# Joining two of the three matmuls of a split-precision projection into one of 512 columns, with a copy and an addition behind it

### What is the reference?

```python
def peer_ffn(x_n, w_q, subkeys, u_tab, v_tab):
    ...
        e = jnp.take_along_axis(cidx, cp, axis=-1)
        g = jax.nn.softmax(cs, axis=-1)
        act = jax.nn.gelu(jnp.einsum('nd,nhkd->nhk', xt, u_tab[e], preferred_element_type=jnp.float32))
        return jnp.einsum('nhk,nhkd->nd', (g * act).astype(xt.dtype), v_tab[e])
```

### What was edited?

In the 66 late tiles of each layer up to tile 125, the hi weights meet X-hi and X-lo side by side in one matmul of 512 columns (X-hi's product in the bank's first half, X-lo's in its second), and lo x X-hi is still a matmul of 256 columns into the first half. ScalarE copies the second half to `LOWX`, VectorE adds it to the first half, and the gelu waits for that. VectorE's late product moves to the end of its slot. The last two tiles keep their three passes.

```diff
+TWO_PART = P - 2 - FIRST_G
...
-        XH = at("XH", R0, [P, DC, TOK], F32R)
-        XL = at("XL", R0 + 2304, [P, DC, TOK], F32R)
+        XHL = at("XHL", R0, [P, 2, DC, TOK], F32R)
+        XH, XL = XHL[:, 0], XHL[:, 1]
...
+        LOWX = [at(f"LOWX{b}", NX + 3 * D + SEQ * b, [P, SEQ]) for b in range(2)]
...
+                def two_part(i, s, after_late=True):
+
+                    if after_late:
+                        pe.wait_ge(h_late, i * SLOTS + LATE * l + s - 3 - FIRST_G)
+                    else:
+                        pe.wait_ge(h_evac, i * SLOTS + QROWS * l + 16 + s - 3)
+                    both = ps[s][:].rearrange("p (a n) -> p a n", a=2)
+                    for half in range(2):
+                        k = 2 * s + half
+                        pe.wait_ge(lo_ready, i * (2 * SLOTS) + SPLIT[u] + k + 1)
+                        for c in range(4 * half, 4 * half + 4):
+                            w = slice((c % 4) * P, (c % 4 + 1) * P)
+                            pe.matmul(both, hi[k % 4][:, w], XHL[:, :, c, 0:SEQ],
+                                      start=c == 0, stop=c == DC - 1, skip_group_check=True)
+                            mm = pe.matmul(ps[s][:, 0:SEQ], lo[k % 4][:, w], XHL[:, 0, c, 0:SEQ],
+                                           start=False, stop=c == DC - 1, skip_group_check=True)
+                        mm.then_inc(mm_done, 1)
...
                 for s in range(SLOTS):
-                    three_passes(FIRST_G // SLOTS, s, u, QROWS * l + 16)
+                    two_part(FIRST_G // SLOTS, s, False)
                     g_batch(FIRST_G // SLOTS, s)
                 with pe.Fori(FIRST_G // SLOTS + 1, P // SLOTS - 1) as i:
                     for s in range(SLOTS):
-                        three_passes(i, s, u, QROWS * l + 16, True)
+                        two_part(i, s)
                         g_batch(i, s)
-                for s in range(SLOTS):
+                for s in range(2):
+                    two_part(P // SLOTS - 1, s)
+                for s in range(2, SLOTS):
                     three_passes(P // SLOTS - 1, s, u, QROWS * l + 16, True)
...
+                def low_x(i, s, first=False):
+
+                    n = i * SLOTS + s - FIRST_G + TWO_PART * l
+                    if not first:
+                        act.wait_ge(h_summed, n - 1)
+                    act.activation(LOWX[s % 2][:], ps[s % SLOTS][:, SEQ:], ACT.Copy).then_inc(lowx_ready, 1)
+
+                def summed_gelu(i, s):
+
+                    act.wait_ge(h_summed, i * SLOTS + s - FIRST_G + TWO_PART * l + 1)
+                    late_gelu(i, s)
+
                 def late_tile(i, s):
                     split(i, s, f"u{l}")
-                    late_gelu(i, s - 2)
-
-                h_tile(FIRST_G // SLOTS, 0)
-                h_tile(FIRST_G // SLOTS, 1)
-                for s in (2, 3):
-                    late_tile(FIRST_G // SLOTS, s)
-                with act.Fori(FIRST_G // SLOTS + 1, P // SLOTS) as i:
+                    low_x(i, s - 2)
+                    summed_gelu(i, s - 3)
+
+                i0 = FIRST_G // SLOTS
+                h_tile(i0, 0)
+                h_tile(i0, 1)
+                split(i0, 2, f"u{l}")
+                low_x(i0, 0, True)
+                split(i0, 3, f"u{l}")
+                low_x(i0, 1, True)
+                summed_gelu(i0, 0)
+                with act.Fori(i0 + 1, P // SLOTS) as i:
                     for s in range(SLOTS):
                         late_tile(i, s)
+                summed_gelu(P // SLOTS - 1, 1)
...
+                def sum_parts(i, s):
+
+                    dve.wait_ge(lowx_ready, i * SLOTS + s - FIRST_G + TWO_PART * l + 1)
+                    t = ps[s % SLOTS][:, 0:SEQ]
+                    dve.tensor_tensor(t, t, LOWX[s % 2][:], ALU.add).then_inc(h_summed, 1)
+
...
-                    if not first or s >= 2:
-                        late_mult(i, s - 2)
+                    if not first or s >= 1:
+                        sum_parts(i, s - 1)
                     if not final:
                         oh_j(i, s + 1, 2)
                         oh_j(i, s + 1, 3)
+                    if not first or s >= 2:
+                        late_mult(i, s - 2)
...
                 for s in range(-2, 2):
+                    if s < 1:
+                        sum_parts(last, s + 1)
                     late_mult(last, s)
```

More of the change, by code:

```diff
@@ L294, in build @@
         gate_ready = sem("gate_ready")
+        lowx_ready, h_summed = sem("lowx_ready"), sem("h_summed")
         k_done, k_evac, vv_done, vv_evac, ao_ready, ot_done = map(sem, (
```

### What did one profiled run look like?

How to read it: one execution, slowest core, us unless ns; L and a number is a source line. 1 busy time by engine, 2 the same in 40 slices (tenths; PEclk the granted TensorE clock), 3 DMA queues, 4 the chain that set the end, 5 groups by cost and what they waited for, 6 DMA issues and landing times.

```text
span 2068.2 us, 40571 instructions
## 1 busy us (share of the span) xinstructions
PE 2007.0 (97%) x12978; PEld 1789.0 (86%) x12978; DVE 1431.6 (69%) x3285; ACT 968.8 (47%) x1955; POOL 895.5 (43%) x736
## 2 busy tenths in 40 slices
PE   7999999999999999999998999999999999999997
PEld 5789999999998888887665589999999998888886
DVE  4443997677768887886315244996777768877886
ACT  2635557444445555554114235556444445555554
POOL 0036998766672111220000056998766662112220
PEclk9999999999999999999999999999999999999999
DMA  4343555444449987885825043555444458988882
GB/s 156 102 165 129 183 183 182 154 142 140 138 144 319 314 306 258 298 292 203 327 85 203 33 160 131 186 184 179 147 142 140 138 179 309 315 288 275 294 294 104
DMA packets 117413, 409.50 MB, mean 198 GB/s; under 512 B 14658, under 2 KB 15842, under 8 KB 116322
## 3 DMA queue, kind: packets, MB, share of 16 engines
q1 hardware_dynamic: 94752, 333.75, 45.6%
q0 software_dynamic: 18432, 67.12, 10.9%
q10 hardware_dynamic: 4162, 7.82, 1.0%
HBM read 406.84 MB, written 1.66 MB: 198 GB/s over the span
## 4 chain that ended last, share of the span: by engine, by line
PE 60%; issue 24%; POOL 14%; DMA 1%; POOLq 0%; DVE 0%; ACTq 0%; ACT 0%; DVEq 0%
PE ps L530 32%; POOL lo L1593 14%; PE ps L438 7%; PE ps L439 7%; PE ps L437 7%; PE ps L506 6%; DMA wg<-in_wg 1%; POOLq L1592 0%; PE ps L382 0%; DVE X L1120 0%; POOLq L1597 0%; PE ps L553 0%; ACTq L922 0%; DVE RT L1116 0%; ACTq L924 0%
## 5 line engine op out<-in xcount | busy, mean ns | idle before, releaser
L1593 POOL TENSOR_TENSOR lo<-raw,hi 128x512 fp32r<-128x512 f32 x576 | 743.6, 1294 | 490.6 <-ACT hi L818 446.8
L818 ACT ACTIVATE hi<-raw 128x512 fp32r<-128x512 f32 x1088 | 654.3, 624 | 490.7 <-PE ps L439 490.6
L437 PE MATMUL ps<-XH,hi 128*128 128x256 f32 x2048 | 584.6, 285 | 0.7 <-POOL lo L1593 0.7
L438 PE MATMUL ps<-XL,hi 128*128 128x256 f32 x2048 | 581.0, 284 | 0.0
L439 PE MATMUL ps<-XH,lo 128*128 128x256 f32 x2048 | 577.5, 282 | 0.0
L530 PE MATMUL ps<-hi,WH 128*128 128x512 f32 x1024 | 398.3, 389 | 0.0
L530 PE MATMUL ps<-hi,WL 128*128 128x512 f32 x1024 | 398.3, 389 | 0.0
L530 PE MATMUL ps<-lo,WH 128*128 128x512 f32 x1024 | 398.3, 389 | 0.0
L437 PEld LDWEIGHTS ps<-XH,hi 128*128 128x128 f32 x2048 | 390.5, 191 | 1.1 <-POOL lo L1593 1.1
L438 PEld LDWEIGHTS ps<-XL,hi 128*128 128x128 f32 x2048 | 388.8, 190 | 0.0
L439 PEld LDWEIGHTS ps<-XH,lo 128*128 128x128 f32 x2048 | 384.5, 188 | 0.0
(11 more groups left out here) (268 smaller groups left out, 2267.3 us busy)
## 6 DMA issues: line engine op xcount, KB each, us to landing
raw<-in_stream SPq DMA_DIRECT2D x592, 512.0 KB, 3.3
pg<-in_pool SPq DMA_DIRECT2D x64, 320.0 KB, 5.4
SK<-in_sk ACTq DMA_DIRECT2D x2, 1024.0 KB, 8.3
X<-in_x SPq DMA_DIRECT2D x1, 1152.0 KB, 5.8
out_y<-X SPq DMA_DIRECT2D x1, 1152.0 KB, 4.2
wg<-in_wg ACTq DMA_DIRECT2D x1, 1024.0 KB, 10.5
rows<-in_u_rows,SE POOLq DMA_INDIRECT x64, 5.1
rows<-in_v_rows,SE POOLq DMA_INDIRECT x64, 5.3
```

Source lines behind the costliest of these rows:

```text
L437: pe.matmul(ps[s][:, 0:n], h, xh[:, c, 0:n], start=c == 0, stop=False)
L438: pe.matmul(ps[s][:, 0:n], h, xl[:, c, 0:n], start=False, stop=False)
L818: act.activation(hi[k % 4][:], raw[s][:, half * HALF:(half + 1) * HALF], ACT.Copy)\
L1593: pool.tensor_tensor(lo[k % 4][:], raw[k // 2][:, half], hi[k % 4][:].bitcast(F32), ALU.subtract)\
```

### What were the times without the change?

| what | value |
|---|---|
| median of 3 runs | 2069.66 us (2068.74 to 2070.76) |
| span of the profiled execution | 2068.2 us |
| TensorE busy | 2007.0 us, 97% |
| VectorE busy | 1431.6 us, 69% |
| ScalarE busy | 968.8 us, 47% |
| GpSimd busy | 895.5 us, 43% |

### What happened to the run time?

New time over old: 0.9943, so faster.

| | kernel before | kernel changed |
|---|---|---|
| median | 2069.59 us (4 runs, 2068.74 to 2070.76) | 2056.98 us (4 runs, 2052.02 to 2062.65) |
| ratio, 95% interval | | 0.9943 [0.9925, 0.9961] |
| span of the profiled execution | 2068.2 us | 2060.8 us |
| TensorE instructions | 12978 | 11922 |

The change made the kernel 12.6 us faster by the medians. The profiled execution of the changed kernel is one of its two longer ones.

The account below looks back on a forecast made before the run. The prediction took TensorE to set the late first projection's pace: 0.09 us less a tile, 12 us over 132 tiles, with a bit taken off for the stage's end, giving 2058.5 us, between 2055.5 and 2064.

Parts of the forecast that it names:

- main term: Late tiles of the first projection: a chunk falls to 0.345 us, a tile by 0.09 us, 132 tiles by 12 us.
- TensorE bounds the late tiles, so what it saves reaches the end: Late first projection: TensorE has no gap, VectorE is busy 38 of 50 us; one slot takes 3.72 us.
- The gain is one matmul's fixed cost per chunk; the columns stay: Late-tile chunks: still 768 columns; one 512-column matmul at 0.226 us replaces two of 256 at 0.238 us together.
- The copy, the addition and their waits lie beside TensorE: Late tiles: ScalarE's copy of 0.37 us and VectorE's addition of 0.41 us; four PSUM banks give release three slots.
- VectorE keeps some 0.35 us in hand: Late tiles: VectorE's slot grows from about 2.83 to 3.25 us, under the new slot of 3.63 us.
- The late end of the stage: Before the second projection: ScalarE's first split waits for one more sum and gelu; buffers should cover it, a bit taken off.
- The strongest other side: Late tiles: VectorE's chain and waits exceed 3.9 us a slot; 0.2 us lost in 132 slots, 2096 us; slower: 0.05.

### Why was the prediction right?

What set the result: **two matmuls of 256 columns became one of 512, over the same columns, and TensorE, which sets the pace of this stage, takes 0.010 us less a chunk and 0.073 us less a tile.** Over 132 tiles that is 9.6 us, and the median fell by 12.6 us, to 2056.98 us; 2058.5 had been forecast, in a range of 2055.5 to 2064. The mechanism was right. That the forecast came within 1.5 us is in part luck: its main term was 2.4 us too large, and the clock of the measured runs gave about 3 us that it had not counted on. In a second set of runs the same kernel took 2058.88 us, 10.7 us below the kernel before beside it.

- *TensorE bounds the late tiles, so what it saves reaches the end.* Held. Before and after, TensorE shows no gap there. The stage from the first to the last batch shrank from 236.8 to 232.2 us in each layer, and the second projection behind it kept its length.
- *The gain is one matmul's fixed cost per chunk; the columns stay.* Held, and shown by undoing it alone: with the matmul taken apart again, but the copy, the addition and the new order kept, the kernel took 2070.13 us, 1.0002 [0.9993, 1.0011] of the kernel before, and the stage was 236.8 us. The fixed part is what the 512-column matmuls show: 0.226 us, not 2 x 0.119.
- *Its size: 12 us.* The mechanism was right, the term a little large. A chunk went from 0.357 to 0.347 us, so 0.010 where 0.012 was taken; a tile saves 0.073 us with the batch beside it, not 0.09 (8 x 0.012 is 0.096, which the forecast cut to 0.09), and the sum is 9.6 us, not 12. The forecast had added the paces of two unmixed streams, 0.226 + 0.119 = 0.345 us; taking turns, the pair takes 0.347. The 0.007 us between 8 x 0.010 and 0.073 is within the reading error of starts given to 0.01 us over six chunks.
- *The other 3 us of the median are clock, not work.* The late stage takes 232.2 us in both layers in every profile with the joined matmul, with or without the addition, as long as VectorE gets nothing more to do. Two profiles of the changed kernel differ by 3.7 us in span (2060.8 and 2057.1), and 3.5 of them arise between the layers, in code that wasn't touched. Times go with the granted clock: at a mean of 0.988 the changed kernel took 2058.8 to 2059.1 us and the kernel before 2066.8 to 2072.0; at 0.991 it was 2052.0 to 2052.9 against 2063.5 for the kernel before in its one such run. At like clock the two are some 11 us apart. Take from each profiled span what the granted clock lacked of the full one, summed over stretches of 2.5 us (an estimate): then 2031.9 to 2032.8 us are left for the four profiles with the joined matmul (as it stands, twice; without the addition; with one more VectorE operation), and 2040.9 to 2042.8 for the three without it; the means are 9.6 us apart. So the work accounts for the stage's 9.6 us and, within the 1 to 2 us by which these sums scatter, for no more. The higher clock itself did come more often with the joined matmul, in 6 of 14 runs at 0.990 or above, against 2 of 48 without it (the runs that have the clock on record). Whether the change brings that about, and how, no run shows.
- *The copy, the addition and their waits lie beside TensorE.* Held. Left out, they gave nothing: 2057.21 us, the stage 232.2 us, and VectorE waited 0.32 us a slot more.
- *VectorE keeps some 0.35 us in hand.* Right in direction, somewhat large. The sum of busy times left out that VectorE pauses for 0.15 to 0.22 us between the late product and the application, which now follow each other. One more operation of 0.32 us a slot left the time at 2053.31 us (one run), but VectorE's slot in the first layer became 3.73 us, 0.06 us above TensorE's 3.67. So about 0.26 us had been in hand there. The four banks hid the excess for 48 slots, and then that stage grew by 0.8 us. Two such operations made the kernel 2098.79 us.
- *The late end of the stage, for which a bit was taken off.* It cost nothing: from the last batch to the second projection of the first layer it is 11.5 us before (610.4 to 621.9) and 11.4 after (607.5 to 618.9).
- *The strongest other side, VectorE's chain with its new order.* That way, at 2096 us, is real but was not reached. The pause before the application, which now waits for the product just ahead of it, is 0.15 to 0.22 us once VectorE sets the pace; it was hidden in VectorE's wait for TensorE, 28.0 us over 61 slots, 0.46 us each.

The Trainium skill, in "TensorE: Matmul & The Clock Gate", section "Back-to-back issue gap", gives an isolated matmul its columns at 2.4 GHz and about 2.5 ns more, and says that a stream of loads and matmuls keeps another pace, about 131 ns at 512 columns. No such pace is seen here. The trace agrees with a fixed part but not with its size: here 512 columns come every 226 ns, which is 13 above 213, and 256 every 119, 12 above 107, each with its own weight load; the measurement decides. By that page's 2.5 ns the change would have brought 1056 x 2.5 ns = 2.6 us, an estimate that the 9.6 us of the stages rule out. Whether the fixed part belongs to the matmul or to the weight load in front of it stays open: every matmul here has one load, and no run parted them.

### What carries over to other kernels?

Where TensorE sets the pace, count matmuls as well as columns: two of 256 columns that share their weights are worth joining into one of 512, and here each join was worth 9 ns (9.6 us over 1056 joins). Before moving work to another engine, read that engine's wait per slot (here 0.46 us after the change), and take off the pauses between its own dependent instructions that this wait hides (here 0.15 to 0.22 us). What is left, some 0.26 us, is free. An operation of 0.32 us was 0.06 us a slot too much, two were 0.38 us too much. A queue of buffers hides such an excess at first, for 48 slots of the small one and ten of the large one, so look at the end of a stage too; a longer stage would have cost more. Judge a gain of half a per cent by the length of the changed stage in the trace, since the total moves by as much with the granted clock elsewhere.

### What did the runs show of the hardware?

A start flag acts on the whole bank. With a start on each half, the accumulation that had begun in the first half was lost (the first output was off by 0.11 of its size); with a start on the first half alone both halves came out whole, and the time was the same (2070.13 and 2069.05 us). The Trainium skill says so in "PSUM — Partial Sum Buffer", section "The four PSUM rules": two accumulation groups open at once in one bank can't both use the starting flag, as the second clears the marks of the first, whose next matmul then overwrites its partial sum. The outputs fit that.

With nothing changed in the code, the time of one kernel moved by up to 10.6 us (2052.02 to 2062.65), and the kernel before by as much in one series (2063.48 to 2074.09). The mean granted clock went along, from 0.991 to 0.987. A place where this is seen lies ahead of the late stage. TensorE waits 1.80 us there in both kernels and then goes on with the same matmuls of 288 columns. First the kernel before, then the changed one:

```profile
147.86 0.40 PE L437 MATMUL ps<-XGH,hi 128*128 128x288 f32 x1 [1.80 <-DVE QT L1206]
...
149.02 0.29 PE L439 MATMUL ps<-XGH,lo 128*128 128x288 f32 x1
149.15 0.29 PE L437 MATMUL ps<-XGH,hi 128*128 128x288 f32 x1
```

```profile
148.09 0.40 PE L440 MATMUL ps<-XGH,hi 128*128 128x288 f32 x1 [1.80 <-DVE QT L1247]
...
149.21 0.44 PE L442 MATMUL ps<-XGH,lo 128*128 128x288 f32 x1
149.45 0.44 PE L440 MATMUL ps<-XGH,hi 128*128 128x288 f32 x1
```

Before, they come every 0.13 us, at 2.4 GHz. In the changed kernel they come every 0.24 us up to 151.6 us, at 1.2 GHz, and 1.7 us are lost. The same wait is thus followed by the low clock in one execution and not in another. The joined matmul alone doesn't bring it on: with it, but without the addition, and with it and one more VectorE operation, the clock is the full one there (1.00 from 140 to 160 us).
